# Every second late MLP weight load issued from GpSimd's DMA queue instead of SyncE's

**Profiler page.** How to read it: one execution, slowest core, us unless ns; L and a number is a source line. 1 busy time by engine, 2 the same in 40 slices (tenths; PEclk the granted TensorE clock), 3 DMA queues, 4 the chain that set the end, 5 groups by cost and what they waited for, 6 DMA issues and landing times.

```text
span 514.9 us, 7271 instructions; the slowest of 8 cores (509.3 to 514.9 us)
## 1 busy us (share of the span) xinstructions
PE 486.5 (94%) x2810; PEld 423.2 (82%) x2810; DVE 367.2 (71%) x465; ACT 284.8 (55%) x424; POOL 86.8 (17%) x64
## 2 busy tenths in 40 slices
PE   0899999999999999999999997999999999999994
PEld 0688878899888998889989986888888878888883
DVE  0879996783366525671079986989876589987992
ACT  1872353331243113752255887767777479998771
POOL 0203332252141602440122100000100001000130
PEclk9999999999999999999999998999999999999998
DMA  7984607441165514484059799999999799999961
GB/s 181 330 242 108 197 4 217 114 159 64 25 200 156 173 42 89 121 226 137 1 146 324 181 311 306 304 336 301 315 299 316 223 323 313 293 339 294 319 231 41
DMA packets 65347, 106.87 MB, mean 208 GB/s; under 512 B 3321, under 2 KB 25210, under 8 KB 65058
## 3 DMA queue, kind: packets, MB, share of 16 engines
q1 hardware_dynamic: 63874, 103.98, 67.0%
q10 hardware_dynamic: 1440, 2.45, 1.3%
HBM read 103.75 MB, written 2.66 MB: 207 GB/s over the span
## 4 chain that ended last, share of the span: by engine, by line
PE 68%; DVE 14%; issue 5%; DMA 5%; ACT 3%; SPq 2%; POOL 1%; POOLq 0%; DVEq 0%; ACTq 0%
PE bank L860 19%; PE bank L862 19%; PE bank L861 19%; DVE w_lo L1622 8%; PE transpose_banks L885 3%; DMA w_raw<-in_w_b_proj 3%; PE bank L946 2%; DMA w_raw<-in_w_in 2%; SPq L713 2%; PE score_banks L931 1%; PE score_banks L930 1%; POOL natural L841 1%; PE score_banks L860 1%; DVE x_t_squared L1687 1%; PE score_banks L862 1%
## 5 line engine op out<-in xcount | busy, mean ns | idle before, releaser
L1622 DVE TENSOR_TENSOR w_lo<-w_raw,w_hi 128x1024 fp32r<-128x1024 f32 x170 | 206.9, 1258 | 16.6 <-POOL w_hi L789 12.9
L1246 ACT ACTIVATE w_hi<-w_raw 128x1024 fp32r<-128x1024 f32 x128 | 128.6, 1053 | 20.3 <-DMA w_raw<-in_w_ff 6.1
L860 PE MATMUL bank<-w_hi,x_t_hi 128*128 128x256 f32 (+1 forms) x288 | 86.8, 301 | 0.0
L861 PE MATMUL bank<-w_lo,x_t_hi 128*128 128x256 f32 (+1 forms) x288 | 84.9, 295 | 0.0
L862 PE MATMUL bank<-w_hi,x_t_lo 128*128 128x256 f32 (+1 forms) x288 | 84.9, 295 | 0.0
L789 POOL TENSOR_SCALAR w_hi<-w_raw 128x1024 fp32r<-128x1024 f32 x38 | 46.8, 1238 | 127.5 <-PE bank L862 97.7
L860 PE MATMUL bank<-x_t_hi,w_hi 128*128 128x512 f32 x128 | 52.0, 406 | 16.7 <-DVE x_t_lo L1679 15.4
L860 PEld LDWEIGHTS bank<-w_hi,x_t_hi 128*128 128x128 f32 x288 | 55.1, 191 | 2.4 <-issue 1.1
L861 PEld LDWEIGHTS bank<-w_lo,x_t_hi 128*128 128x128 f32 x288 | 55.1, 191 | 1.6 <-issue 0.5
L862 PEld LDWEIGHTS bank<-w_hi,x_t_lo 128*128 128x128 f32 x288 | 55.1, 191 | 1.3
L1759 DVE CUSTOM_DVE_ANT_0 scores<-score_banks,bias_tile 128x1024 f32<-128x1024 f32 x16 | 19.6, 1225 | 50.4 <-PE score_banks L931 49.9
(11 more groups left out here) (217 smaller groups left out, 953.8 us busy)
## 6 DMA issues: line engine op xcount, KB each, us to landing
w_raw<-in_w_ff SPq DMA_DIRECT2D x64, 512.0 KB, 11.8
w_raw<-in_w_in SPq DMA_DIRECT2D x32, 512.0 KB, 9.6
w_raw<-in_w_gate SPq DMA_DIRECT2D x16, 512.0 KB, 10.4
w_raw<-in_w_ckv SPq DMA_DIRECT2D x16, 512.0 KB, 13.8
x_t<-in_x_keys_t SPq DMA_DIRECT2D x8, 512.0 KB, 11.8
bias_tile<-row_scratch SPq DMA_DIRECT2D x8, 512.0 KB, 6.7
w_raw<-in_w_b_proj SPq DMA_DIRECT2D x8, 512.0 KB, 13.9
w_raw<-in_w_a_proj SPq DMA_DIRECT2D x8, 512.0 KB, 13.5
```

Of the source, the lines that this page charges most:

```text
L860: mm(acc, ah, bh, start=start, stop=False)
L861: mm(acc, ah, bl, start=False, stop=False)
L1246: A(WH[slot][:], WR[RAW[high][0]][:], ACT.Copy).then_inc(w_hi_act, 1)
L1622: V.tensor_tensor(WL[slot][:], WR[RAW[split][0]][:], WH[slot][:].bitcast(F32), ALU.subtract).then_inc(w_lo, 1)
```

**Timings so far.**

| | before |
|---|---|
| median of 3 runs | 519.39 us (518.82 to 576.36) |
| the profiled execution | 516.75 us, its slowest core's span 514.9 us |
| spans of the 8 cores | 509.3 to 514.9 us |
| TensorE busy | 486.5 us (94%) |
| VectorE / ScalarE / GpSimd busy | 367.2 / 284.8 / 86.8 us |
| DMA packets of SyncE's queue (q1) | 103.98 MB, 67.0% of the 16 engines' span |
| `w_raw<-in_w_ff`, issue to landing | 64 loads of 512 KB, median 11.8 us |

**Computes.**

```python
def reference(x, mem, ...):
    ...
    hn = rmsnorm(h, norm_mlp_g[l])
    h = h + jnp.square(jax.nn.relu(hn @ w_ff1[l])) @ w_ff2[l]
    return rmsnorm(h, final_norm_g)
```

**Patch.** From the second unit of the fifth up block on (the 18th MLP unit, and then every second one, 24 in all), GpSimd's program issues the load; SyncE issues the others. GpSimd's loads stand in its program behind the power of `h2` and before the last multiplication. The waits before each load, the slots and the shapes are the same. Each slot gets a second semaphore for what GpSimd loads, and ScalarE waits on the one of the queue that loaded the unit.

```diff
+TWO_QUEUES = FIRST["up", 4]
...
+        w_loaded_pool = [sem(f"w_loaded_pool_{i}") for i in range(RAW_SLOTS)]
...
+        def in_raw(u):
+
+            slot = RAW[u][0]
+            by_pool = [v for v in range(TWO_QUEUES + 1, u + 1, 2) if RAW[v][0] == slot]
+            if u > TWO_QUEUES and (u - TWO_QUEUES) % 2:
+                return w_loaded_pool[slot], 16 * len(by_pool)
+            return w_loaded[slot], 16 * (LOADS[u] - len(by_pool))
+
+        def load_unit(waits, queue, u):
+
+            matrix, row, col, row_tiles = UNITS[u]
+            src = t[matrix][row:row + row_tiles * P, col:col + KT * P // row_tiles]
+            slot, after = RAW[u]
+            if after:
+
+                kind, n = after
+                if kind == "unit":
+                    waits.wait_ge(w_lo, n + 1)
+                else:
+                    waits.wait_ge(tensor_done, n)
+            queue.dma_start(unit_view(WR[slot], u), src.rearrange("(k p) n -> p k n", p=P)).then_inc(in_raw(u)[0], 16)
...
             def load_units(lo, hi):
                 for u in range(lo, hi):
...
+                    if u < TWO_QUEUES or (u - TWO_QUEUES) % 2 == 0:
+                        load_unit(sp, nc.sync, u)
...
             power("h1", C_H1, 1)
             power("h2", C_H2, 1)
+            for u in range(TWO_QUEUES + 1, len(UNITS), 2):
+                load_unit(pool, nc.gpsimd, u)
             pool.wait_ge(*in_sbuf("down", 0))
...
-                    act.wait_ge(w_loaded[RAW[high][0]], 16 * LOADS[high])
+                    act.wait_ge(*in_raw(high))
```

**Outcome.** Change in run time: +3.7%.

| | before | after |
|---|---|---|
| median of 4 runs | 520.39 us | 539.83 us (538.41 to 541.08) |
| ratio, 95% interval | | 1.0371 [1.0336, 1.0406] |
| the profiled execution | 516.75 us, span 514.9 us | 538.41 us, span 536.6 us |
| TensorE busy | 486.5 us (94%) | 492.9 us (92%) |
| DMA over the span | 208 GB/s | 199 GB/s |

The change costs 3.7%, some 19 us. Every core shows it: their spans are now 525.5 to 536.6 us. Ratios leave disturbed runs out.

What follows compares the result with a forecast made beforehand. TensorE sets the MLP's pace with the DMA engines just as full; gain about 0, late start 0, hole absorbed by slack, plus 0 to 2 us for uneven arrival, gave 520 us, range 516.5 to 530.

Steps and rivals of the forecast that it cites:

- TensorE sets the pace, the DMA engines are just as full, a second queue adds no rate and no gain: MLP, 440 to 505 us: TensorE always busy, DMA about 1.0 at 312 GB/s; SyncE's issuing doesn't bind, gain about 0.
- 0 to 2 us for uneven arrival of odd and even units: MLP loads split over two queues: uneven landing adds 0 to 2 us to a sum of otherwise 0.
- The way to the other side: GpSimd issues slowly or gets under half the engines: 48 units at 2.1 us, not 1.68; about 533 us; slower-by-over-2% chance 0.16.
- The first odd unit is issued 9 us late; it is in time: GpSimd starts after `h2` power at 426.2 us, SyncE near 417; TensorE reads near 447, landing up to 12: costs 0 us.
- A hole of an estimated 2 us in the transfers fits into 7 us of slack: SyncE's even units stop at the 17 slots; the 2 us hole fits the end's slack: 11 us less some 4.

**Why the prediction was wrong.**

The forecast was 520 us, no change, with 530 us as the upper end; measured were 539.83 us against 520.39 us.

A unit is one 512 KB load of weights, numbered in the order of use; from unit 16 on SyncE loads the even ones and GpSimd the odd ones. **The main cause** is that the two queues, reading at once, don't get equal shares, while the work was split in equal parts. GpSimd's packets carry 4096 bytes and SyncE's 2048, and the DMA engines took as many of each (1317 and 1323 from 450 to 475 us, in the slowest core after). SyncE's even units fell behind until they took up to 42 us from issue to landing, where a load had taken 17.4 us at most (slowest cores). ScalarE, VectorE and TensorE use the units in order, so they stood before an even unit while the odd ones lay in SBUF: ScalarE waited 27.9 us for loads, 6.1 us before. With the work matched to the shares alone (two units of three through GpSimd) the ratio fell from 1.0371 to 1.0189, and, with the first loads in time, from 1.0241 to 1.0017: 1.8 to 2.2 points, 9 to 12 us. **The second cause** is the late start behind the power of `h2`: with the first loads put ahead of it the ratio fell from 1.0371 to 1.0241, and, with matched shares, where more units had waited behind it, from 1.0189 to 1.0017: 1.3 to 1.7 points, 7 to 9 us. Both repaired, the kernel is at 1.0017 [0.9995, 1.0040] of the one before. With the odd units on ScalarE's queue instead, whose packets are of 2048 bytes like SyncE's, it is at 1.0028, and with GpSimd's queue alone from unit 24 on at 1.0031: neither a second queue as such nor GpSimd's queue as such is slow. Each of these differences is uncertain by some 0.4 to 0.6 points, so that both causes are real is shown, and that the first is the larger one is not clear of noise.

Point by point:

- *TensorE sets the pace, the DMA engines are just as full, a second queue adds no rate and no gain.* Right. With ScalarE's queue as the second one the time was 1.0028 of before. The Trainium skill states this in "DMA: Bandwidth & Descriptors", under "Issuing engines are not separate DMA queues": all queues run on the same 16 engines, and another issuer saves only issue time. The runs agree for matched shares; with shares that don't fit the work it cost 2.4%, and 3.7% with the late start.
- *"0 to 2 us for uneven arrival of odd and even units".* This is the step that failed. It took for granted that two queues with half of the units each move side by side. They drifted apart by up to 25 us (unit 46 landed at 500.6 us, unit 47 at 475.6 us). At 487.6 us 31 units behind unit 16 had landed, 13 even and 18 odd; in order they would reach unit 47, but the last that could be used was 43. By that time 37 units had landed before the change.
- *The way to the other side: "its queue gets less than its half of the engines", 2.1 us for each unit, about 533 us.* The size of the rate was near: from the landing of unit 16 to the last one, the 47 units took 2.05 us each on the slowest core, where they had taken 1.70 us. The direction was wrong: GpSimd's queue got more than its half and SyncE's less, which is why giving GpSimd more units made the kernel faster.
- *The first odd unit is issued 9 us late; it is in time.* For that unit it was: landed at 435.2 us, copied at 439.3 us. The lateness was 15 us, not 9, since unit 17 had been issued at 411.5 us before and the power of `h2` ended at 426.2 us; the prediction took it for unit 18, issued at 417.0 us. It also put TensorE's first product with unit 17 near 447 us; in the trace of the kernel before, six products a unit counted back from the last, it stands at 441.5 us. Behind it the next five odd units had piled up too, and they made the hole.
- *A hole of an estimated 2 us in the transfers fits into 7 us of slack.* Both were mis-sized. The hole was about 5 us. And the last unit before the change had landed at 500.7 us, not at 497, as its copy shows:

```profile
500.73 1.06 ACT L1246 ACTIVATE w_hi<-w_raw 128x1024 fp32r<-128x1024 f32 x1 [0.22 <-DMA w_raw<-in_w_ff]
```

  From there to TensorE's end at 508.2 us are 7.5 us, and less the 4 us of copy, split and product 3.5 us are left. With the first loads put ahead of the power the ratio fell by 1.3 points, so the hole did not fit into the slack.

**Where the 19 us show.** The chain of waits of the changed kernel has one piece of DMA where there were TensorE's products:

```profile
467.79 0.23 PE bank L878
468.22 38.35 DMA w_raw<-in_w_ff
506.60 1.07 ACT w_hi L1262
```

TensorE began unit 44 at 499.3 us, and in the slowest core before the change at 480.8 us (20 units of six products, 0.23 us each, ahead of its end at 508.2 us). Of these 18.5 us 2.7 are not the change's: the power of `h2`, which stands ahead of the first load that moved, already began at 427.44 us where it had begun at 424.77 us. That leaves 15.8 us up to unit 44. From there TensorE took 30.8 us to its end at 530.1 us, where it had taken 27.4 us: 3.4 us more. Together these are 19.2 us, the measured loss.

**What stays open.** From 470 to 500 us the engines moved 162 to 266 GB/s though they were 0.91 to 0.99 busy; a packet of GpSimd's lasted 369 ns and one of SyncE's 174 ns on the mean of all cores from 475 to 480 us, after 206 and 108 ns from 440 to 445 us. The same dip came with the first loads in time and every second unit on GpSimd's queue (179 GB/s at 0.90 from 470 to 480 us, slowest core), and with two units of three but the first loads late (211 GB/s at 0.98 from 480 to 490 us), where GpSimd's units were the ones that came up to 15 us behind. It didn't come with both repairs or with ScalarE's queue (278 and 289 GB/s from 470 to 480 us). Within the run with the first loads in time it came on core 7 (175 GB/s at 0.96), where an even unit landed up to 27 us behind a later odd one, and not on core 6 (321 GB/s), where that was 10 us at most and the span was 513.6 us. So it goes with the two streams far apart in the weights; how much of the 1.8 to 2.2 points is this dip and how much the wrong order, which of them comes first, and what slows the packets, no run here tells apart.

**What to carry to other kernels.**

Where loads are used in order, two queues that work at once have to deliver in nearly that order too. Compare the packet size and the bytes of each queue in the profile and give each the share of the work that it gets of the engines, or let only one be busy at a time. A load that moves to another engine's program also inherits that engine's waits: look at what stands ahead of it. When the DMA engines are full and the engine behind them still starves, look at each queue's time to landing, not at the DMA share.

**What the runs showed of the hardware that was not expected.**

- GpSimd's load of 512 KB in rows of 2048 bytes went out in 4096-byte packets, SyncE's and ScalarE's in 2048-byte ones; cut into two pieces of 256 KB, GpSimd's packets were still 4096 bytes.
- GpSimd's queue by itself was as fast as SyncE's (311 to 318 GB/s). A load occupied GpSimd for 0.72 us.
- In one execution, with the first loads in time and every second unit on GpSimd's queue, one core lost nothing that shows (span 513.6 us, 340 GB/s from 450 to 470 us) while another moved 245 GB/s there and took 526.4 us.
- TensorE came back from a 6.5 us stall at the lower of its two clocks (1.2 GHz of 2.4). In the rows below of the changed kernel products follow at 0.23 us before it, and at 0.43 us after it; the step was 0.23 us again only after 502.8 us, and the granted clock of 490 to 500 us was 0.67. Most of that cost nothing: the twelve products from 490.1 us on ended at 495.6 us, and the next data came at 499.3 us.

```profile
483.03 0.39 PE L877 MATMUL bank<-w_lo,ff_t_hi 128*128 128x512 f32 x1
483.26 0.39 PE L878 MATMUL bank<-w_hi,ff_t_lo 128*128 128x512 f32 x1
490.10 0.76 PE L876 MATMUL bank<-w_hi,ff_t_hi 128*128 128x512 f32 x1 [6.46 <-DVE w_lo L1638]
...
491.09 0.63 PE L878 MATMUL bank<-w_hi,ff_t_lo 128*128 128x512 f32 x1
491.52 0.63 PE L876 MATMUL bank<-w_hi,ff_t_hi 128*128 128x512 f32 x1
```
